# A two-layer hybrid decoder trunk on eight cores: first transfers in two queues, GLU rows stored with their history, C copies ahead of the sample norm, and one scaling moved to ScalarE

**Profile.** How to read it: one execution, slowest core, us unless ns; L and a number is a source line. 1 busy time by engine, 2 the same in 40 slices (tenths; PEclk the granted TensorE clock), 3 DMA queues, 4 the chain that set the end, 5 groups by cost and what they waited for, 6 DMA issues and landing times.

```text
span 1553.2 us, 25547 instructions; the slowest of 8 cores (1540.0 to 1553.2 us)
## 1 busy us (share of the span) xinstructions
PE 1478.5 (95%) x8696; PEld 840.4 (54%) x8770; DVE 761.5 (49%) x1318; ACT 571.9 (37%) x1135; POOL 443.9 (29%) x661
## 2 busy tenths in 40 slices
PE   4799999999899999999999999999998999999996
PEld 1354444445665666666565544444566566666654
DVE  4464433432876444372368444343187644433267
ACT  2355543002253653211235544300225365321045
POOL 1514351112612551111441625111161255111110
PEclk9899999999999999999999999999999999999998
DMA  8727554455536548435466455445553754553643
GB/s 174 132 60 173 78 92 70 88 80 88 103 57 98 78 69 150 70 57 94 72 104 115 72 83 90 73 85 80 89 104 64 93 78 68 87 84 81 124 109 111
DMA packets 116636, 142.74 MB, mean 92 GB/s; under 512 B 50496, under 2 KB 59616, under 8 KB 116448
## 3 DMA queue, kind: packets, MB, share of 16 engines
q0 software_dynamic: 59408, 106.08, 45.0%
q1 hardware_dynamic: 57104, 35.04, 8.3%
HBM read 232.13 MB, written 16.95 MB: 160 GB/s over the span
## 4 chain that ended last, share of the span: by engine, by line
PE 86%; DVE 5%; DMA 4%; issue 3%; ACT 1%; SPq 0%; DVEq 0%; POOL 0%; ACTq 0%; POOLq 0%
PE pb L471 49%; PE pb L696 28%; PE pb L484 5%; DMA R<-gd 2%; PE pb L509 1%; DMA WS<-w_in 1%; PE pb L554 1%; PE pb L569 1%; DMA H<-xt 1%; DVE H L929 1%; DVE RS L1089 1%; DVE RS L1090 0%; DVE R L1074 0%; DVE R L1100 0%; SPq L1377 0%
## 5 line engine op out<-in xcount | busy, mean ns | idle before, releaser
L471 PE MATMUL pb<-N,WS 128*128 128x384 bf16 (+2 forms) x3588 | 632.2, 337 | 14.6 <-DVE R L1100 7.2
L471 PEld LDWEIGHTS pb<-N,WS 128*128 128x128 bf16 x3616 | 354.6, 98 | 284.5 <-issue 20.1
L696 PE MATMUL pb<-R,WS 128*128 128x512 bf16 (+2 forms) x2540 | 457.7, 337 | 1.1
L696 PEld LDWEIGHTS pb<-R,WS 128*128 128x128 bf16 x2560 | 250.1, 98 | 196.9 <-issue 1.0
L1180 DVE TENSOR_SCALAR pb<-pb 128x512 f32<-128x512 f32 (+2 forms) x320 | 189.4, 596 | 257.5 <-PE pb L471 238.6
L781 ACT ACTIVATE SQ<-H 128x512 bf16<-128x512 f32 (+2 forms) x256 | 139.5, 547 | 446.7 <-DVE H L1187 390.5
L881 ACT ACTIVATE R<-pb 128x512 bf16<-128x512 f32 (+2 forms) x320 | 162.1, 514 | 211.6 <-DVE pb L1180 211.2
L471 PE MATMUL pb<-R,WS 128*128 128x512 bf16 (+2 forms) x1005 | 190.3, 339 | 4.1 <-ACT R L841 3.1
L1186 DVE TENSOR_TENSOR pb<-pb,RS 128x512 f32<-128x512 f32 (+2 forms) x80 | 47.6, 596 | 287.6 <-PE pb L696 287.4
L1255 POOL DMA_DIRECT2D WS<-w_down x128 | 67.7, 532 | 383.9 <-PE pb L696 285.9
L471 PEld LDWEIGHTS pb<-R,WS 128*128 128x128 bf16 x1016 | 99.6, 98 | 83.1 <-issue 6.6
(11 more groups left out here) (142 smaller groups left out, 1101.6 us busy)
## 6 DMA issues: line engine op xcount, KB each, us to landing
WS<-w_up POOLq DMA_DIRECT2D x128, 256.0 KB, 4.2
WS<-w_down POOLq DMA_DIRECT2D x128, 256.0 KB, 4.4
WS<-w_in POOLq DMA_DIRECT2D x59, 256.0 KB, 5.2
WS<-w_out POOLq DMA_DIRECT2D x32, 256.0 KB, 5.3
WS<-w_pg POOLq DMA_DIRECT2D x32, 256.0 KB, 4.4
H<-xt SPq DMA_DIRECT2D x16, 256.0 KB, 10.7
yt<-H SPq DMA_DIRECT2D x2, 2048.0 KB, 11.3
gd<-R SPq DMA_DIRECT2D x12, 256.0 KB, 2.9
```

The lines of the kernel that those rows point to most:

```text
L471: ins = nc.tensor.matmul(pb[:, 0:cols], self.slot(i)[:, k0 + k, :], rhs(k), start=(at == 0), stop=(at == len(order) - 1))
L696: ins = nc.tensor.matmul(pb[:, 0:t.w], self.slot(i)[:, k, :], self.HID[:, kq * 8 + k, t.lo:t.lo + t.w], start=(kq == 0 and k == 0), stop=( ...
```

**Timings so far.**

| what | value |
|---|---|
| time, median of 3 | 1560.29 us (1557.44 to 1561.73) |
| profiled execution | 1554.25 us; span of its slowest core 1553.2 us |
| TensorE busy | 1478.5 us, 95% of the span |
| VectorE, ScalarE, GpSimd busy | 49%, 37%, 29% |
| granted TensorE clock, mean of each core | 0.985 to 0.991 |

**Computes.**

```python
def trunk_layer(h, ...):                      # two layers; prompt (zero history) and samples (given history)
    n = rms_norm(h, g_mix)
    a_v, a_g, u_b, c_b, c_c, c_x = split(n @ w_in)
    glu = a_v * sigmoid(a_g)                                   # 384 channels
    ya = causal_depthwise_conv(concat(st_a, glu), conv_a_w) + conv_a_b      # 31 taps
    out_a = silu(layer_norm(ya, ln_a_g, ln_a_b))
    out_b = pooled_means(concat(st_p, u_b)) -> per-group linear map, scale  # 256 channels
    ve = concat(st_c, c_c * c_x)                               # 384 channels
    out_c = c_b * causal_depthwise_conv(ve, conv_c_w)          # 3 taps
    h = h + concat(out_a, out_b, out_c) @ w_out
    m = rms_norm(h, g_mlp)
    h = h + square(relu(m @ w_up)) @ w_down
    h = h + sigmoid(rms_norm(h, g_ple) @ w_ple_gate) * (p_i @ w_ple_proj)
```

**Change tried.** Pass 0's start: x of the first tile is issued from two queues (SyncE and ScalarE), the second tile's x follows with no wait, and the weights wait for the first chunk of x alone. The second tile's squares go to a ring of 12 buffers between the first tile's projections; its GLU projections come ahead of its pooling projections; the Ln and Tanh tables are loaded ahead of their use. DG is built in parts. Pass 0 adds the convolution's rows on GpSimd, as the other passes did already. GLU rows are written with room for four columns of history, so that a shuffled row comes back whole. In passes 1 and 3 the C copies come before the rest of the sample norm, and in all passes ScalarE multiplies by the short convolution's newest tap.

```diff
@@ first_steps
-    out = [s for c in range(8) for s in (("sq", "nx", c, t_a), ("sum", "nx", c, t_a))] + rest(t_a)[8:]
-    out += [("u", "", i, t_a) for i in range(2)] + [("a", "", 0, t_a)] + squares(t_b)[:NSQ] + [("a", "", j, t_a) for j in (1, 2)]
-    out += [s for c in range(8) for s in ([("sq", "nx", c, t_b)] if c >= NSQ else []) + [("sum", "nx", c, t_b)]] + rest(t_b)[8:]
-    return out + [("u", "", i, t_b) for i in range(2)] + [("a", "", j, t_b) for j in range(3)]
+    out = [s for c in range(8) for s in sq(t_a, c) + sums(t_a, c)] + rest(t_a)
+    out += [("u", "", i, t_a) for i in range(2)] + [("a", "", 0, t_a)] + sq(t_b, 0, 1) + [("a", "", 1, t_a)] + sq(t_b, 2, 3, 4)
+    out += [("a", "", 2, t_a)] + sq(t_b, 5, 6, 7) + sums(t_b, *range(8)) + rest(t_b)
+    return out + [("a", "", j, t_b) for j in range(3)] + [("u", "", i, t_b) for i in range(2)]
@@ mix_order
         if n == 0:
             out[4:4] = [("c", 0, t) for t in tiles]
-            out += [("ln", 0, None), ("silu", 0, None)]
+            out += [("ln", 0, None), ("scale", 0, None), ("silu", 0, None)]
         else:
-            out += [("c", 0, tiles[0]), ("ln", 0, None)] + [("c", 0, t) for t in tiles[1:]] + [("silu", 0, None)]
-        out += [("c", 1, tiles[0]), ("silu", 1, None)] + [("c", 1, t) for t in tiles[1:]] + [("silu", 2, None)]
+            out += [("c", 0, tiles[0]), ("ln", 0, None)] + [("c", 0, t) for t in tiles[1:]]
+            out += [("scale", 0, None)] + ([("ln_s", 0, None)] if seg else []) + [("silu", 0, None)]
+        out += [("c", 1, tiles[0]), ("silu", 1, None)] + [("c", 1, t) for t in tiles[1:]] + [("scale", 1, None), ("silu", 2, None)]
         out += [("silu_s", 0, None)] if seg else []
-        return out + [("c", 2, t) for t in tiles] + [("pool", 0, None)] + gates(2, 3, 4, 5)
+        return out + [("c", 2, t) for t in tiles] + [("scale", 2, None), ("pool", 0, None)] + gates(2, 3, 4, 5)
@@ ln_sums (TensorE)
-            if n > 0 and g == 5:
+            if g == 5:
                 pe.wait_ge("ln_acc", n)
...
+                for a in range(8):
+                    row = self.ACC[:, a, :] if a < 4 else self.YQ[:, 16 + a, :]
+                    ins = nc.tensor.matmul(self.PB[self.bank_of[("ln_s", n)]][:, 0:128], self.BKF[:], row, start=(a == 0), stop=(a == 7))
@@ ScalarE
+                elif what == "scale":
+                    act.wait_ge("v", n, j, SEG_TILES[seg][-1].idx)
+                    if j:
+                        act.wait_ge("mix_c", n, j - 1, SEG_TILES[seg][-1].idx)
+                    else:
+                        act.wait_ge("mm", "ln_s", n)
+                    nc.scalar.activation(self.RS[:, 0:1024].rearrange("p (s m) -> p s m", s=8), self.V[:, 2:10, :], AF.Copy,
+                                         scale=self.col(P_CCW + l * 9 + 6 + j)).then_inc(*M.inc("cw", n, j))
...
-        act.wait_ge("prm_in")
+        t = SEG_TILES[0][0]
+        for c in range(1, 8, 2):
+            nc.scalar.dma_start(out=self.H[:, c, t.h0:t.h0 + t.w], in_=self.xt[:, c, t.h0:t.h0 + t.w]).then_inc(*M.dma("x_in%d_t0" % c))
+        nc.scalar.dma_start(out=self.PRM[:], in_=self.prm).then_inc(*M.dma("prm_in"))
...
+                    if n == 0 and t.li:
+                        warm(AF.Ln)
                     inverse(kind, n - 1, t)
-                    if n > 0 and t is SEG_TILES[PASSES[n - 1][1]][-1]:
+                    if n == 0 or t is SEG_TILES[PASSES[n - 1][1]][-1]:
                         warm(AF.Tanh)
@@ VectorE
-            nc.vector.scalar_tensor_tensor(self.MIX[:, j, t.lo:t.lo + t.wp], s[:, 0:t.wp], 1.0, av[:, 0:t.wp],
-                                           op0=ALU.add, op1=ALU.mult).then_inc(*M.inc("glu", n, j, t.idx))
+            nc.vector.scalar_tensor_tensor(self.GLU[:, j, t.s0:t.s0 + t.ph, 4:132], s[:, 0:t.wp].rearrange("p (s m) -> p s m", s=t.ph), 1.0,
+                                           av[:, 0:t.wp].rearrange("p (s m) -> p s m", s=t.ph), op0=ALU.add, op1=ALU.mult
+                                           ).then_inc(*M.inc("glu", n, j, t.idx))
...
-            chained(nc.vector.tensor_scalar(acc, self.V[:, 2:10, :], w2, None, op0=ALU.mult))
+            dve.wait_ge("cw", n, j)
@@ GpSimd
-        load(0)
-        load(1)
-        pool.wait_ge("x_in7", 0)
-        for i in range(2, NSLOT):
+        pool.wait_ge("x_in0_t0")
+        for i in range(NSLOT):
             load(i)
         nc.gpsimd.dma_start(out=self.PW[:], in_=self.pw).then_inc(*M.dma("pw_in"))
-        pool.wait_ge("x_in_t1")
...
+                if i - 10 == begin[0]:
+                    pool.wait_ge("tw", 0, 1)
+                    add_conv(0)
@@ SyncE
-            nc.sync.dma_start(out=self.GQ[:, j * 8:j * 8 + 8, 4:132], in_=self.gd[n, j].rearrange("(p q m) -> p q m", p=128, q=8)
+            nc.sync.dma_start(out=self.GQ[:, j * 8:j * 8 + 8, :], in_=self.gd[n, j].rearrange("(p q m) -> p q m", p=128, q=8)
                               ).then_inc(*M.dma("gq%d" % j, n))
...
-        nc.sync.dma_start(out=self.PRM[:], in_=self.prm).then_inc(*M.dma("prm_in"))
+        load_x(SEG_TILES[0][0])
         nc.sync.dma_start(out=self.BKF[:], in_=self.blk).then_inc(*M.dma("blk_in"))
         nc.sync.dma_start(out=self.MSK[:], in_=self.msk).then_inc(*M.dma("blk_in"))
-        load_x(SEG_TILES[0][0])
-        sp.wait_ge("x_in7", 0)
         nc.sync.dma_start(out=self.WT, in_=self.wt[0]).then_inc(*M.dma("wt_in", 0))
         load_x(SEG_TILES[0][1])
...
             shuffle_in(n, 0)
+            shuffle_in(n, 1)
             shuffle_out(n, 2)
-            shuffle_in(n, 1)
             shuffle_in(n, 2)
```

More of the change, by code:

```diff
@@ L137, in first_steps, with sq, sums @@
     t_a, t_b = SEG_TILES[0]
-    def squares(t):
-        return [("sq", "nx", c, t) for c in range(8)]
+    def sq(t, *cs):
+        return [("sq", "nx", c, t) for c in cs]
+    def sums(t, *cs):
+        return [("sum", "nx", c, t) for c in cs]
     def rest(t):
-        return [("sum", "nx", c, t) for c in range(8)] + [("norm", "nx", 0, t)] + [("nm", "nx", c, t) for c in range(8)]
-    out = [s for c in range(8) for s in (("sq", "nx", c, t_a), ("sum", "nx", c, t_a))] + rest(t_a)[8:]
-    out += [("u", "", i, t_a) for i in range(2)] + [("a", "", 0, t_a)] + squares(t_b)[:NSQ] + [("a", "", j, t_a) for j in (1, 2)]
-    out += [s for c in range(8) for s in ([("sq", "nx", c, t_b)] if c >= NSQ else []) + [("sum", "nx", c, t_b)]] + rest(t_b)[8:]
-    return out + [("u", "", i, t_b) for i in range(2)] + [("a", "", j, t_b) for j in range(3)]
+        return [("norm", "nx", 0, t)] + [("nm", "nx", c, t) for c in range(8)]
+    out = [s for c in range(8) for s in sq(t_a, c) + sums(t_a, c)] + rest(t_a)
+    out += [("u", "", i, t_a) for i in range(2)] + [("a", "", 0, t_a)] + sq(t_b, 0, 1) + [("a", "", 1, t_a)] + sq(t_b, 2, 3, 4)
+    out += [("a", "", 2, t_a)] + sq(t_b, 5, 6, 7) + sums(t_b, *range(8)) + rest(t_b)
+    return out + [("a", "", j, t_b) for j in range(3)] + [("u", "", i, t_b) for i in range(2)]
 def later_steps(n):
@@ L213, in h_label @@
     if n + 1 <= 1:
-        return ("x_in%d" % c, t.idx) if t.idx == 0 else ("x_in_t%d" % t.idx,)
+        return ("x_in%d_t%d" % (c, t.idx),) if t.idx < 2 else ("x_in_t%d" % t.idx,)
     return "h", "ple", n - 1, c, t.idx
@@ L240, in declare @@
         self.blk = di("blk", [128, 128]); self.msk = di("msk", [128, 16])
-        self.gd = self.nc.dram_tensor("gd", [LAST + 1, 3, 128 * 1024], BF16).ap()
+        self.gd = self.nc.dram_tensor("gd", [LAST + 1, 3, 128 * 8 * 132], BF16).ap()
         self.yd = self.nc.dram_tensor("yd", [LAST + 1, 3, 128 * 1024], BF16).ap()
@@ L285, in carve @@
             return v
-        self.MIX = carve("R", [8, SEGW], BF16)
+        self.GLU = carve("R", [3, 8, 132], BF16)
+        early = at["R"] = self.mix_at(8) * 2
         self.NP = carve("R", [8, SEGW], BF16)
         sums = at["R"]
-        early = 8 * SEGW * 2
         self.UTW = {first: [carve("R", [8, 130], F32, lo=(early if first else sums) + i * 4160) for i in range(4)]
@@ L293, in alloc @@
         self.YQ = carve("R", [NQ, 128], F32)
+        self.XQ = [carve("R", [512], BF16, lo=sums + i * 1024) for i in range(12)]
         self.YM = carve("R", [NQ, 128], BF16, lo=at["R"])
@@ L340, in alloc @@
         self.YSS = self.SQ[1][:, 384:432].rearrange("p (a b) -> p a b", a=3)
-        self.GC = sb("GC", [128, NQ, 4], BF16)
+        self.GC = sb("GC", [128, 3, 8, 4], BF16)
         self.VC = sb("VC", [128, 3, 2], F32)
@@ L349, in rings @@
     def rings(self):
-        self.sig_of, self.sq_of, self.fin_of = {}, {}, {}
+        self.sig_of, self.sq_of, self.fin_of, self.first_of = {}, {}, {}, {}
         def ring(of, size):
@@ L360, in ring @@
             return put
-        sig, sq, fin = ring(self.sig_of, 2), ring(self.sq_of, NSQ), ring(self.fin_of, 8)
+        sig, sq, fin, first = ring(self.sig_of, 2), ring(self.sq_of, NSQ), ring(self.fin_of, 8), ring(self.first_of, 12)
         for n, (l, seg) in enumerate(PASSES):
@@ L369, in rings @@
                 elif what == "sq":
```

(111 more changed lines are left out.)

9 lines of the change are left out of this document (4 added, 5 removed).

**Estimate beforehand.** TensorE was taken as 95% busy, so only its waits could go: 11 us at the start and pass 0 plus 9 us in passes 1 and 3 make 20, of which 17 were taken: 1543 us, between 1531 and 1554.

**Outcome.** The edit cost 1.5% of the run time.

The changed kernel is slower: against executions of the kernel before, the ratio is 1.0147 with a 95% interval of 1.0116 to 1.0177, from executions of 1576.88 and 1586.68 us against 1554.21 to 1561.73 us. Executions in which the cores of one die showed a lower granted clock (of the changed kernel 1620.84 and 1830.26 us) are left out here and in the experiments. Core 0 lost 8.9 us; over cores 0 to 5 the mean span rose by 14.1 us, from 1547.6 to 1561.7 us. The size of the ratio rests on two executions, the shorter of which is 1.2% above the median before (1558.87 us).

What follows compares the result with a forecast made beforehand.

Steps and rivals of the forecast that it cites:

- the read back is one whole row a partition: 3 us: Pass 0: the wait for the GLU rows should go, also because pooling projections now cover it; 3 us.
- the shorter read of GLU rows takes perhaps half: Passes 1 and 3: about half of the two other waits for GLU rows goes; 3 us.
- 3 us of weights: Start of pass 0: first tile's gate projections wait for weights until 36.29; reordering the same bytes gives only about 3 us.
- 3 us at the second tile's norm: Pass 0: early squares and ScalarE's table loaded ahead leave about 4.3 us of gap before the second tile, 3 us less.
- The sums moved to GpSimd: Pass 0: four of six groups of fp32 sums, about 1 us each, leave TensorE for GpSimd; 2 us net.
- the C copy ahead and the first scaling on ScalarE: Passes 1 and 3: copy ahead (2.5) and first scaling on ScalarE (0.75) take nearly all of TensorE's wait; 6 us.
- moving the other two scalings gains nothing: Passes 1 and 3: scalings of the second and third channel block follow right on their input, so no gain.
- The way forecast for ending slower: First weights land about 10 us late, eight RS hand-overs cost 1 us more each, nothing else gained: 1578 us.
- The slower case: Whole kernel: the outcome of ending slower than before, chance 0.05, against 0.84 for faster by over 0.3%.
- 11 forecast: Start and pass 0: sum of weights, second tile's norm, GLU-row wait and GpSimd sums, 11 us.
- 9 forecast: Passes 1 and 3: 6 us from C copy and first scaling plus 3 us from shorter GLU read, 9 us.
- 20 forecast, 17 taken: Whole span: all terms sum to 20 us; 17 taken because some gains overlap or turn into the next wait.

**Why the prediction was wrong.**

The prediction was 1543 us, between 1531 and 1554, and faster; the kernel is 1.5% slower. Its main cause is the one part of the change that was forecast as a gain and looked at from one side only: the GLU rows that go through DRAM were made 264 bytes long, begun every 264 bytes, and such a write landed in 6.8 to 9.4 us from its issue (median of each core), where 256-byte rows had taken 2.7 to 3.6 us. With the 256-byte rows alone put back, and all else of the change kept, the kernel took 1548.2 to 1549.4 us, ratio to the kernel before 0.9912 (0.9894 to 0.9930). On cores 0 to 5 TensorE's wait for the rows is 26.7 us on average in the changed kernel and 8.0 us with the rows put back, 18.7 us less, and the mean span is 18.9 us shorter (1561.7 and 1542.8 us).

- The failed step is "the read back is one whole row a partition: 3 us", and for the other passes "the shorter read of GLU rows takes perhaps half" of the waits, 3 us more. The read did not get shorter (median 6.0 us before, 7.0 us after, on core 0), and the write ahead of it, whose rows of 256 bytes became 264, was left out of the sum. TensorE's wait for the shuffled rows was to fall by 6 us; it rose from 8.8 to 27.2 us on core 0, with the long waits at the second or third channel block, whose reads stand behind the slow writes: 4.00 us in pass 0, 6.95 in pass 1, 4.47 and 1.31 in pass 2, 8.40 in pass 3. With the 256-byte rows put back the wait of pass 0, 4.3 us before, is gone on core 0, though the read is again eight pieces a partition, so the whole row was not needed for it; the wait of pass 1 stays (4.2 us before, 4.5 us).
- Why the write is slow was taken apart by where rows lie in DRAM, in kernels with all else of the change. 256-byte rows packed: 3.4 to 4.7 us over the cores. 256-byte rows begun every 320 or every 288 bytes: 3.9 to 5.1 us. 256-byte rows begun every 264 bytes: 8.0 to 10.4 us, and one execution took 1587.7 us. Rows of 264 bytes begun every 512: 5.3 to 6.9 us, and 1565.7 us. So for 256-byte rows it is not the gap between them, but beginnings and ends that lie off multiples of 32 bytes. In all these kernels with 256-byte rows they come out of an SBUF tile with 264 bytes a row, so the place in SBUF does not part them. Three things stay open: whether beginnings or ends count, whether a length above 256 bytes costs by itself, and whether it matters that neighbouring rows meet in one piece of 32 bytes. What the memory or the DMA engines do with such a row no trace here shows. The Trainium skill, page "DMA: Bandwidth & Descriptors", section "Specifications", says that below 512 bytes a transfer becomes a read-modify-write. All rows here are below 512 bytes, and of them the 256-byte rows landed in 2.9 us and the 264-byte rows in 7.2 us, so that line is not what parts the two. The same page of the Trainium skill, section "How a descriptor splits into AXI transactions", has a descriptor (one contiguous piece of a transfer) that does not start at a multiple of 256 bytes fetch unused bytes from the multiple below, at a cost (it tells of reads). Rows begun every 288 or 320 bytes landed in 4.7 us on core 0, against 3.5 us with all starts at multiples of 256, so for these writes a start off 256 costs at most about 1.2 us there.
- The order of the transfers, the second block's read now ahead of the third block's write, looked like a cause, since that write stood 4.0 and 4.7 us behind its data in passes 0 and 2. With the old order put back the kernel took 1584.6 us, ratio 1.0142: it is not.
- The wait costs more than itself: behind 8.40 us of idle time TensorE ran at a granted clock of 0.50, and a group of 20 matmuls took 2.29 us, not 1.28 us.
- The start of pass 0 was forecast as 3 us of weights and 3 us at the second tile's norm. With the 256-byte rows put back the first tile's projections on core 0 ended 6.7 us earlier (about 44.0 to 37.3 us), and the gap to the second tile's projections grew from 8.0 to 9.2 us: ScalarE's last square in it waited 2.69 us for the last chunk of the second tile's x. The sum, 5.6 us by the second tile's first projection, came out near the forecast by luck: the first term was twice its size, and the second a loss of 1.2 us.
- The sums moved to GpSimd were to give 2 us. The stretch of pass 0 that holds them, 25.1 us before, took 23.6 us with the 256-byte rows put back. But 2.73 us of it had been the wait for the GLU rows, which is gone, so of the 1.5 us nothing is left for the sums: TensorE waits 1.19 us for GpSimd and 3.38 us for ScalarE's square in their place. This term failed too, by about 3 us.
- Passes 1 and 3 were to gain 6 us by the C copy ahead and the first scaling on ScalarE. The stretch behind the convolutions fell from 36.7 and 36.9 us to 33.8 and 34.1 us with the 256-byte rows put back, 5.7 us in all: right. That moving the other two scalings gains nothing was right too: VectorE waits 0.88 us for ScalarE's in pass 1, where its own took 0.75.
- The way forecast for ending slower, first weights landing 10 us late and 1 us more at each of eight hand-overs of a buffer between ScalarE and VectorE, did not come: TensorE waited 2.7 us for these weights on core 0 of the changed kernel (5.4 before), and the scaling that VectorE waits for costs it about 0.1 us more than its own did. The slower case had a chance of 0.05, and it came by a way that the forecast did not name.
- With the 256-byte rows put back, the start and pass 0 gained 9.1 us on core 0 (11 forecast), passes 1 and 3 gained 6.3 us (9 forecast), and the span 13.6 us (20 forecast, 17 taken).

Stretches of TensorE on core 0 in us, each from the start of its first matmul to the start of what follows:

| stretch | before | changed | changed, 256-byte rows put back |
|---|---|---|---|
| start to the first convolution | 70.4 | 66.8 | 62.8 |
| pass 0, first convolution to the long run of projections | 25.1 | 24.1 | 23.6 |
| pass 1, the same | 19.9 | 22.6 | 19.3 |
| pass 2, the same | 15.3 | 21.1 | 15.3 |
| pass 3, the same | 15.4 | 23.3 | 15.4 |
| pass 1, from there to the gate projections | 36.7 | 35.6 | 33.8 |
| pass 3, the same | 36.9 | 33.9 | 34.1 |
| span of core 0 | 1552.1 | 1561.0 | 1538.5 |

The loss sits in the convolution stretches of passes 1 to 3 (2.6, 5.7 and 7.9 us), which hold the wait for the rows, and it eats the 3.6 us of the start and the 4.1 us of the two later stretches.

**What to carry to other kernels.**

When a change makes a transfer's far side tidier, price both sides: here the pieces saved in the read were paid for in the write that must land first. Rows that go to DRAM in small pieces should begin and end on multiples of 32 bytes at least (in these runs 256-byte rows every 288 or 320 bytes landed nearly as soon as packed ones, and every 264 bytes took at least 1.7 times as long; 16 bytes was not tried); a few columns of history may be cheaper to set by an engine than to carry. And where several parts are changed at once, put each back alone: here one part turned a gain of 0.9% into a loss of 1.5%.

**What was not expected of the hardware.**

A write of 256-byte rows from SBUF to DRAM took 2.7 to 3.6 us with rows packed in the kernel before and 3.4 to 4.7 us with rows packed in the changed kernel, 3.9 to 5.1 us with 32 or 64 bytes left between rows, and 8.0 to 10.4 us with 8 bytes between. A read of the same region went from eight pieces of 256 bytes a partition to one of 2112 bytes with no gain: 6.0 and 7.0 us on core 0, and 4.9 us in the changed kernel with eight pieces and packed 256-byte rows put back.
